# A streaming-encoder layer on eight cores: x asked for later, a third FFN chunk of its own, transposes by tile, group 0 reordered

## The diff under test

SyncE issues the x loads of groups 2 and 3 after the second GLU store of the stage, not at its start, and in group 0 the GLU stores ahead of the transposes. The first FFN portion's load is cut in three, the third chunk by itself with its own semaphore. The conv's second transposes go over tiles outside and channel blocks inside. In group 0 the row sums go ahead of the last GLU product on TensorE, the squares of x move on ScalarE, and on VectorE the second GLU, the bias and the reordered x tiles change places.

```diff
@@ -35,7 +35,7 @@
 SEMS = (
 
     "d_cpk", "d_g1", "d_xh", "d_x0", "d_x1", "d_x2", "d_x3", "d_wb0", "d_wb1", "d_wv0", "d_wv1", "d_wu", "d_wst", "d_bsb", "d_wout",
-    "d_g2", "d_g3", "d_wa_0", "d_wa_1", "d_wb_0", "d_wb_1", "d_wd_0", "d_wd_1", "d_hsth", "d_hst0", "d_hst1", "d_hst2", "d_hst3", "d_hs0", "d_hs1",
+    "d_g2", "d_g3", "d_wa_0", "d_wa_1", "d_wb_0", "d_wb_1", "d_wm", "d_wd_0", "d_wd_1", "d_hsth", "d_hst0", "d_hst1", "d_hst2", "d_hst3", "d_hs0", "d_hs1",
     "d_T0", "d_T1", "d_y0", "d_y1", "d_y2", "d_y3",
 
     "a_warm", "a_sq1", "a_T", "a_gv", "a_gu", "a_th", "a_thh", "a_cT", "a_cn", "a_si", "a_sq2", "a_sl", "a_sq3",
@@ -274,20 +274,16 @@
             sp.wait_ge(s["v_gluh"], 1)
             sp.dma_start(out=h_d[:, 0:HALO].rearrange("(k c) t -> c k t", c=128),
                          in_=hsth.rearrange("p (k t) -> p k t", k=4)).then_inc(s["d_hsth"], 16)
+            store_h(0, 2)
             transpose_tile(tile_of(4))
-            store_h(0, 2)
+            store_h(0, 3)
             transpose_tile(tile_of(5))
-            store_h(0, 3)
             transpose_tile(tile_of(6))
             transpose_tile(tile_of(7))
             load_hs(0, 0)
             load_hs(0, 1)
             for g in range(1, NG):
-                if g < NG - 1:
-                    for k in range(4):
-                        sp.wait_ge(s["a_sq1"], tile_of(4 * g + k) + 1)
-                        load_x(4 * g + 4 + k)
-                else:
+                if g == NG - 1:
                     sp.wait_ge(s["v_xs"], NT + 1)
                     sp.dma_start(out=grow[:], in_=rows_d[:, D:2 * D]).then_inc(s["d_g2"], 16)
                 store_h(g, 0)
@@ -295,6 +291,10 @@
                     transpose_tile(1 + NT)
                     transpose_tile(1 + NT + 1)
                 store_h(g, 1)
+                if g < NG - 1:
+                    for k in range(4):
+                        sp.wait_ge(s["a_sq1"], tile_of(4 * g + k) + 1)
+                        load_x(4 * g + 4 + k)
                 load_hs(g, 0)
                 if g == NG - 1:
                     transpose_tile(1 + NT + 2)
@@ -357,10 +357,13 @@
                 b, n, f0 = p % 2, PORTIONS[p], OFFS[p] * 1024
                 if p >= 2:
                     gp.wait_ge(s["p_gu"], 2 * NG * OFFS[p - 1])
-                for lo, hi, done in ((0, HEAD, f"d_wa_{b}"), (HEAD, n, f"d_wb_{b}")):
+                parts = ((0, HEAD, f"d_wa_{b}"), (HEAD, n, f"d_wb_{b}"))
+                if p == 0:
+                    parts = (parts[0], (HEAD, HEAD + 1, "d_wm"), (HEAD + 1, n, "d_wb_0"))
+                for lo, hi, done in parts:
+                    if p == 0 and lo == HEAD:
+                        gp.wait_ge(s["d_hs1"], 64 * NG)
                     lo, hi = 1024 * lo, 1024 * hi
-                    if p == 0 and lo:
-                        gp.wait_ge(s["d_hs1"], 64 * NG)
                     gp.dma_start(out=wgb[b][:, lo:hi], in_=wg_d[:, f0 + lo:f0 + hi]).then_inc(s[done], 16)
                     gp.dma_start(out=wub[b][:, lo:hi], in_=wu_d[:, f0 + lo:f0 + hi]).then_inc(s[done], 16)
 
@@ -526,16 +529,18 @@
                             ins.then_inc(s["p_E1"], 1)
                             held[b] = (s["a_cn"], 4 * g + j + 1)
 
-            def stage_E2(g, k):
-                b, lo = E2_BANKS[k], 512 * (k % 2)
-                if k % 2 == 0:
-                    wait_bank(b)
+            def stage_E2(g):
+
+                wait_bank(*E2_BANKS)
                 for j in range(4):
                     pe.wait_ge(s["a_cn"], 4 * g + j + 1)
-                    ins = pe.transpose(out=bank16(b)[:, lo + 128 * j:lo + 128 * j + 128],
-                                       in_=cn[j][:, 128 * k:128 * k + 128], identity=identb[:])
-                ins.then_inc(s["p_E2"], 1)
-                held[b] = (s["a_si"], 4 * g + k + 1)
+                    for k in range(4):
+                        b, lo = E2_BANKS[k], 512 * (k % 2)
+                        ins = pe.transpose(out=bank16(b)[:, lo + 128 * j:lo + 128 * j + 128],
+                                           in_=cn[j][:, 128 * k:128 * k + 128], identity=identb[:])
+                        if j == 3:
+                            ins.then_inc(s["p_E2"], 1)
+                            held[b] = (s["a_si"], 4 * g + k + 1)
 
             def stage_F(g, j):
                 b = (F3_BANKS if g == NG - 1 else F_BANKS)[j]
@@ -555,7 +560,10 @@
             def gate_up(ui, c):
                 p, g = UNITS[ui]
                 b, m = p % 2, ffn_chunk(p, g, c)
-                pe.wait_ge(s[f"d_wa_{b}" if c < HEAD else f"d_wb_{b}"], 32 * load_count(p))
+                if p == 0 and c == HEAD:
+                    pe.wait_ge(s["d_wm"], 32)
+                else:
+                    pe.wait_ge(s[f"d_wa_{b}" if c < HEAD else f"d_wb_{b}"], 32 * load_count(p))
                 if c == 0:
                     for j in range(4):
                         pe.wait_ge(*dma_T(1 + NT + 4 * g + j))
@@ -621,13 +629,14 @@
                     for k in range(4):
                         if k == 2:
                             z_halo()
+                        if k == 3:
+
+                            pe.wait_ge(s["v_ones"], 1)
+                            pe.wait_ge(s["v_wst"], 2)
+                            wait_bank(7)
+                            pe.matmul(bank(7), lhsT=ones, rhs=tmp, start=True, stop=True).then_inc(s["p_rs"], 1)
+                            held[7] = (s["v_bias"], 1)
                         z_b(0, k)
-
-                    pe.wait_ge(s["v_ones"], 1)
-                    pe.wait_ge(s["v_wst"], 2)
-                    wait_bank(7)
-                    pe.matmul(bank(7), lhsT=ones, rhs=tmp, start=True, stop=True).then_inc(s["p_rs"], 1)
-                    held[7] = (s["v_bias"], 1)
                 else:
                     for j in range(4):
                         z_v(i, j)
@@ -637,8 +646,7 @@
                     stage_E1(g)
                     z_b(i, 1)
                     z_b(i, 2)
-                    for k in range(4):
-                        stage_E2(g, k)
+                    stage_E2(g)
                     z_b(i, 3)
                 for h in range(4):
                     spatial(i, h)
@@ -782,12 +789,10 @@
                         if k == 2:
                             act.wait_ge(s["p_zh"], 1)
                             act.activation(out=sigh, in_=bank(6, 128), func=AF.Tanh, scale=0.5).then_inc(s["a_thh"], 1)
-                            x_square(4)
                         tanh(glu_of(0, k), ZB_BANKS[k][0])
-                        if k == 2:
-                            x_square(5)
-                            x_square(6)
-                    x_square(7)
+                        if k >= 2:
+                            x_square(2 * k)
+                            x_square(2 * k + 1)
                 else:
                     tanh(glu_of(i, 0), ZB_BANKS[0][0])
                     for k in range(4):
@@ -964,19 +969,16 @@
                 v_normal(4 * i + 2)
                 v_normal(4 * i + 3)
                 if i == 0:
+                    glu(glu_of(0, 1), ZB_BANKS[1][1])
                     dve.wait_ge(s["d_wst"], 16)
                     dve.memset(wstf[64:128, :, 0:64], 0.0).then_inc(s["v_wst"], 1)
                     dve.wait_ge(s["v_wst"], 1)
                     dve.tensor_copy(out=wsT[:], in_=wstf).then_inc(s["v_wst"], 1)
-                    glu(glu_of(0, 1), ZB_BANKS[1][1])
                     dve.wait_ge(s["a_thh"], 1)
                     dve.wait_ge(s["p_zh"], 1)
                     dve.scalar_tensor_tensor(out=hsth, in0=sigh, scalar=1.0, in1=bank(7, 128), op0=ALU.add,
                                              op1=ALU.mult).then_inc(s["v_gluh"], 1)
-                    xs_tile(4)
                     glu(glu_of(0, 2), ZB_BANKS[2][1])
-                    xs_tile(5)
-                    glu(glu_of(0, 3), ZB_BANKS[3][1])
                     dve.wait_ge(s["v_wst"], 2)
                     dve.wait_ge(s["p_rs"], 1)
                     dve.wait_ge(s["d_bsb"], 16)
@@ -985,7 +987,9 @@
                                                        scalar=cpk[:, C_LNB + h:C_LNB + h + 1], in1=bsb[:, h, :],
                                                        op0=ALU.mult, op1=ALU.add)
                     ins.then_inc(s["v_bias"], 1)
-                    xs_tile(6)
+                    xs_tile(4)
+                    glu(glu_of(0, 3), ZB_BANKS[3][1])
+                    xs_tile(5)
                 else:
                     if i + 1 == NG:
                         hn_tile(0)
@@ -1001,8 +1005,8 @@
                     glu(glu_of(i, 3), ZB_BANKS[3][1])
                 for h in range(4):
                     gate_u(i, h)
-                    if i == 0 and h == 1:
-                        xs_tile(7)
+                    if i == 0 and h < 2:
+                        xs_tile(6 + h)
                     elif h % 2 == 1 and 1 <= i < NG - 1:
                         xs_tile(4 * (i + 1) + h // 2)
```

## The program it belongs to

```python
xn = rms_norm(x, norm1_g)
z = xn @ w_in                                     # 1024 -> 2048
u, v = split(gelu(z[..., :1024]))                 # gMLP half
v = layer_norm(v)
sg = einsum('hij,bnjhc->bnihc', masked(w_s), blocks_of_128(v)) + b_s
y_a = u * sg
a, g = split(z[..., 1024:])                       # conv half
h = a * sigmoid(g)                                # GLU
h = causal_depthwise_conv(h, conv_w, 31 taps) + conv_b
y_b = silu(layer_norm(h))
h = x + concat(y_a, y_b) @ w_out
h = h + (silu(rms_norm(h) @ w_gate) * (rms_norm(h) @ w_up)) @ w_down    # 1024 -> 2816 -> 1024
y = rms_norm(h, final_norm_g)
```

## Baseline

| What | Value |
|---|---|
| time, median of 3 runs | 727.2 us (726.51 to 728.12) |
| the profiled execution's own time | 727.98 us |
| its span, slowest core | 726.4 us (cores 716.9 to 726.4) |
| TensorE busy | 686.4 us, 94% |
| VectorE, ScalarE, GpSimd busy | 43%, 25%, 12% |
| granted TensorE clock, mean | 0.991 |
| granted TensorE clock, 155 to 213 us and 245 to 275 us | 0.97 and 0.89 |

### One profiled run, no edit

How to read it: one execution, slowest core, us unless ns; L and a number is a source line. 1 busy time by engine, 2 the same in 40 slices (tenths; PEclk the granted TensorE clock), 3 DMA queues, 4 the chain that set the end, 5 groups by cost and what they waited for, 6 DMA issues and landing times.

```text
span 726.4 us, 11047 instructions; the slowest of 8 cores (716.9 to 726.4 us)
## 1 busy us (share of the span) xinstructions
PE 686.4 (94%) x3630; PEld 318.9 (44%) x3694; DVE 312.6 (43%) x372; ACT 182.2 (25%) x297; POOL 90.7 (12%) x214
## 2 busy tenths in 40 slices
PE   3989989999999899999999999999999999999994
PEld 1534544544444444444444444444444444444441
DVE  2467266256445235532333233333333333335657
ACT  4332543553443142001100110110101010113233
POOL 2222223223202011010100000100010000001112
PEclk9999999999999999999999999999999999999999
DMA  8979975272169534294241000630005300002224
GB/s 189 177 218 188 195 149 145 59 144 58 46 107 168 96 46 93 52 159 89 53 85 38 1 1 0 116 59 1 1 2 114 59 1 0 1 1 83 92 113 176
DMA packets 50998, 61.26 MB, mean 84 GB/s; under 512 B 31969, under 2 KB 42337, under 8 KB 49794
## 3 DMA queue, kind: packets, MB, share of 16 engines
q1 hardware_dynamic: 46482, 36.97, 20.5%
q0 software_dynamic: 4464, 23.59, 18.5%
HBM read 66.29 MB, written 10.52 MB: 106 GB/s over the span
## 4 chain that ended last, share of the span: by engine, by line
PE 75%; DMA 13%; issue 4%; DVE 3%; POOL 2%; ACT 1%; SPq 1%; POOLq 0%; DVEq 0%; ACTq 0%
PE psall L565 40%; PE psall L578 20%; PE psall L550 6%; DMA h_scratch<-arena 3%; DMA arena<-bsb 2%; PE psall L495 2%; PE psall L450 2%; DMA arena<-w_in 2%; PE psall L508 2%; DMA arena<-h_scratch 2%; DMA arena<-w_up 2%; POOL arena L330 1%; DMA arena<-x 1%; PE psall L535 1%; DMA arena<-arena 1%
## 5 line engine op out<-in xcount | busy, mean ns | idle before, releaser
L565 PE MATMUL psall<-arena 128*128 128x512 bf16 x1379 | 318.2, 382 | 4.5 <-DMA arena<-w_up 2.5
L565 PEld LDWEIGHTS psall<-arena 128*128 128x128 bf16 x1408 | 138.4, 98 | 171.6 <-issue 8.4
L578 PE MATMUL psall<-arena 128*128 128x512 bf16 x690 | 163.5, 379 | 2.0 <-DVE arena L930 1.2
L924 DVE TENSOR_TENSOR arena<-arena,psall 128x512 bf16<-128x512 f32 x88 | 60.5, 688 | 199.4 <-PE psall L565 191.4
L930 DVE TENSOR_TENSOR arena<-arena,psall 128x1024 f32<-128x1024 f32 x80 | 97.6, 1221 | 87.9 <-PE psall L578 87.9
L759 ACT ACTIVATE arena<-psall 128x512 f32<-128x512 f32 x88 | 52.2, 594 | 331.3 <-PE psall L565 331.3
L578 PEld LDWEIGHTS psall<-arena 128*128 128x128 bf16 x704 | 68.7, 98 | 85.0 <-issue 2.7
L682 ACT ACTIVATE arena<-arena 128x1024 bf16<-128x1024 f32 (+1 forms) x49 | 51.8, 1056 | 104.3 <-DVE arena L930 47.1
L450 PE MATMUL psall<-arena 128*128 128x512 bf16 x248 | 57.6, 386 | 1.9 <-DVE arena L872 1.2
L326 POOL TENSOR_SCALAR arena<-arena 128x1 f32<-128x1 f32 (+1 forms) x81 | 21.6, 267 | 297.4 <-ACT arena L682 222.2
L550 PE MATMUL psall<-arena 128*128 128x512 bf16 x251 | 55.6, 379 | 0.3
(11 more groups left out here) (59 smaller groups left out, 280.8 us busy)
## 6 DMA issues: line engine op xcount, KB each, us to landing
arena<-h_scratch SPq DMA_DIRECT2D x32, 270.0 KB, 6.7
arena<-x SPq DMA_DIRECT2D x16, 512.0 KB, 13.0
y<-arena SPq DMA_DIRECT2D x16, 512.0 KB, 2.6
arena<-w_gate POOLq DMA_DIRECT2D x8, 512.0 KB, 8.3
arena<-w_up POOLq DMA_DIRECT2D x8, 512.0 KB, 11.2
arena<-w_in POOLq DMA_DIRECT2D x3, 1024.0 KB, 18.5
arena<-w_down POOLq DMA_DIRECT2D x3, 1024.0 KB, 7.6
arena<-w_down POOLq DMA_DIRECT2D x2, 1280.0 KB, 18.0
```

What stands on the lines that cost most here:

```text
L565: ins = pe.matmul(bank(bk), lhsT=wt[:, 1024 * c + 128 * dc:1024 * c + 128 * dc + 128], rhs=hnT[g][:, dc, :], start=(dc == 0), stop=(dc == 7))
L578: ins = pe.matmul(bank(bk + hf), lhsT=actT[ui % 2][:, c, 128 * j:128 * j + 128], rhs=wdb[p % 2][:, 1024 * c + 512 * hf:1024 * c + 512 * hf ...
L924: dve.tensor_tensor(out=actT[ui % 2][:, c, :], in0=sl[m % 2], in1=bank(PU_BANKS[m % 2]), op=ALU.mult).then_inc(s["v_act"], 1)
```

## A guess before measuring

TensorE, busy 94% of the span, was taken to bound the kernel; 1.5 + 1.9 + 0.8 + 2.5 + 1.6 + 0.5 - 1.3 = 7.5 us gained gave 719.7 us, range 714 to 725.5 us.

## On the chip

Run time went down by 1.1%.

The changed kernel takes 720.22 us (median of 4 runs, 719.21 to 721.64) against 727.66 us (726.51 to 728.25) on the same chip: ratio 0.9894, 95% interval 0.9878 to 0.9909, 7.4 us less. A few executions of these kernels ran up to 13% longer with one die at a lower granted clock; they stand in the medians of this document but not in its ratios. The profiled execution took 720.55 us, with a span of 719.0 us on its slowest core, core 4 (cores 709.9 to 719.0; the kernel before 716.9 to 726.4).

What follows compares the result with a forecast made beforehand.

Steps and rivals of the forecast that it cites:

- Third FFN chunk: First FFN units: loaded alone it has 0.5 MB ahead rather than 1.5, so its 2.54 us weight wait goes; 2.5 us counted.
- slow clock: First FFN units: half of the 3.2 us lost to TensorE's lower clock after waits comes back; 1.6 us counted.
- Conv's second transposes: Mixer groups: going tile by tile hides most of the 2.1 us waits and 0.46 us in the last group; 1.5 + 0.5 counted.
- The overlap that the forecast named: Conv's second transposes: twelve of sixteen no longer need the last normalised tile, hiding most of the 2.1 us wait.
- GLU store behind x: GLU of group 1: buffer held by a 19.22 us store behind 2 MB of x; later x gives back 1.9 us.
- Group 0: Bias ahead of other VectorE work, operand landing at 46.8 us: gating and group 1 start later, 1.3 us lost.
- Late x transposes: Groups 2 and 3: x transposes 4 to 5 us late each time would end at about 729 us; slower 0.06.
- Transposes, chunk and clock: Sum's terms for conv transposes (1.5 and 0.5), third chunk's weight wait (2.5) and slow clock (1.6): 6.1 us gained.
- the other parts: Sum's remaining terms: GLU wait of group 1 +1.9, part of the 1.6 us h reload wait +0.8, group 0 -1.3 us.

## Afterwards

### Why the prediction was right

**Verdict and cause.** Some 7.5 us faster was forecast, at 719.7 us, and 720.22 us was measured against 727.66 us beside it, ratio 0.9894 (0.9878 to 0.9909). The main cause is the two parts that act where TensorE bounds the kernel with nothing behind them to take the gain back: the conv's second transposes going tile by tile, and the third FFN chunk loaded by itself. With these two alone added to the kernel before it took 720.39 us, ratio 0.9859 (0.9818 to 0.9900); the whole change, run again, gave 0.9883. Averaged over the cores' traces, the two parts shorten their stretches by 8.9 us, with and without the rest of the change. The later x loads and the new order of group 0 together change the time by less than the runs can tell. The total came out right, while several of its terms did not.

**Third FFN chunk: right.** Forecast: the 2.54 us wait for weights goes, with part of the slow clock behind it. The stretch shortened by 2.7 us on the mean of the cores, 1.9 us of wait and 0.8 of slow clock; on the slowest core of each trace the chunk's 16 matmuls took 3.63 us instead of 5.08. Before, TensorE's granted clock averaged 0.89 from 245 to 275 us on the slowest core, after it had waited 2.54 us for the weights; after, 1.00. That mean holds a second fall, behind the transposes (0.72 from 261 to 267 us). The Trainium skill ("TensorE: Matmul & The Clock Gate", section "What's actually happening") says that this clock knows two levels, 1.2 and 2.4 GHz, the lower after idling; the matmuls of this trace, at up to 1.47 times their time (5.30 against 3.61 us), agree with part of a stretch at the lower level.

**Conv's second transposes: right in sign, far too small.** Counted were 2.0 us, most of the waits that the trace booked for the last normalised tile. The last three groups gained 1.69 + 2.24 + 2.26 = 6.2 us, about 1.0 of it slow clock, a part of which the sum had booked with the third chunk. What was missed is that the old code waited ahead of each of 16 transposes and the new one ahead of four. With the old order kept and only one wait per group, the kernel took 0.9962 of the time before (0.9933 to 0.9991), and the same three groups shortened by 4.65 us, though no transpose started before the last tile. The overlap that the forecast named is thus worth the other 1.5 us, and the price of the waits, most of the gain, was not in the sum. A wait that is already fulfilled spaces the weight loads at 0.137 us instead of 0.057 us, at a granted clock of 1.00 in both, and is booked nowhere as a wait. The Trainium skill ("TensorE: Matmul & The Clock Gate", section "Architectural detail: the array is 16× 32×32, not 1× 128×128") says that TensorE can pull weight loads ahead of running matmuls. No run here shows whether a wait between them hinders that; the runs show only the wait's price.

**GLU store behind x: half of the cause.** The forecast read a store that took 19.22 us as standing behind 2 MB of x in the queue and took 1.9 us back. x ahead of it does hold it: with x asked for early again, the store took 18.2 to 19.9 us on seven cores, two of which issued it no later than the other large load, the 2 MB of output weights, and 12.7 us on the eighth, where it was issued 1.9 us ahead of that load; with x behind it, a store issued 0.12 us ahead took 1.8 us. But taking x away was not enough. With x behind it the store still took 13.0 to 18.0 us on six of eight cores and landed within 0.2 us of the end of that load; on the slowest core TensorE waited 3.3 us for that GLU. On the mean of the cores this wait was 1.3 us before, 0.8 with the whole change and 3.1 with x early again, so 0.5 us came back where 1.9 was counted. Holding the weights back until the store had landed, x behind it as well, brought it to 1.7 to 1.8 us on all eight cores, and the next store then took 6.3 to 11.9 us beside the load. The stretch from the conv to the projection of group 0 gained 2.2 us by the whole change and grew by 3.3 us with x early again. The Trainium skill ("DMA: Bandwidth & Descriptors", section "Queues, rings and completion order") says that a completion increment lands only after every earlier write of that DMA engine, across its queues. The landing times of those six cores agree with that; no run here separates late data from a late increment.

**Group 0: right in cause, and in size only net.** A loss of 1.3 us was forecast because the bias, whose operand lands near 47 us, now stands ahead of other work on VectorE. That engine waited 6.9 us for it on the slowest core, and the stretch grew by 1.4 us. With the bias alone put back it was 2.8 us shorter, but only 0.8 us (1.6 against a second profile) reached the end: the reload and the transposes come no sooner. So the bias's new place cost twice the 1.3 us, and the rest of group 0's new order, for which nothing was counted, gave 0.7 to 1.4 us of it back (the stretch took 10.28 us with the bias put back, 11.02 to 11.65 with all of the old order).

**Late x transposes: named as the way to lose, and partly there.** The forecast's way to end slower was x transposes late by 4 to 5 us in two groups. From the output projection of group 0 to the conv of group 1 the kernel lost 1.85 us, 2.55 us of waiting at once on the slowest core; the next group lost nothing. The sum had left this out.

**Why the sum still held.** Transposes, chunk and clock were taken at 6.1 us and brought 8.9; the other parts were taken at +1.4 us (1.9 + 0.8 - 1.3) and brought -0.5. The errors nearly cancel, and that is luck; the mean core gained 8.5 us, the time of the slowest 7.4.

### What to carry to other kernels

A row of waits in a tight loop of short TensorE instructions is a cost even where every one is already fulfilled: wait once, or order the loop so that each wait stands ahead of several instructions. When a small store takes ten times its usual time, compare its landing with that of the large loads on other queues before blaming what stands ahead of it in its own. And in this kernel a gain late in the TensorE-bound part carried to the end, while one in front was partly taken back by the next transfer that did not come sooner.

### What the runs showed of the hardware that was not expected

- Fulfilled waits between TensorE's transposes (128x128, bf16, granted clock 1.00): weight loads 0.137 us apart with a wait each, 0.078 with a wait ahead of every fourth, 0.057 with one ahead of sixteen.
- With no x ahead of it, a 128 KB store issued ahead of a 2 MB converting load on another queue, or up to 0.15 us behind, landed in 1.7 to 2.1 us; issued 0.4 to 1.5 us behind, in 13 to 18 us, when the load ended.
- The kernel before measured 727.4 to 730.7 us on the chips used; on the slower one the first spatial product started at 45.8 to 46.4 us (mean of the cores, four kernels), on the others at 44.1 to 45.2. What differs was not looked into.
